# Expert layer of a two-block transformer: all first products computed in the choice phase and kept in DRAM, second products summed over all experts in PSUM

### What is the reference?

```python
def peer_ffn(xn, w_q, keys1, keys2, u_tab, v_tab):   # 512 x 1024, 8 heads, top 16
    q = (xt @ w_q).reshape(T, PEER_HEADS, 2, PEER_HALF)
    s1 = jnp.einsum('thd,kd->thk', q[:, :, 0], keys1)
    s2 = jnp.einsum('thd,kd->thk', q[:, :, 1], keys2)
    v1, i1 = lax.top_k(s1, PEER_TOPK)
    v2, i2 = lax.top_k(s2, PEER_TOPK)
    ...
    top, pos = lax.top_k(cand, PEER_TOPK)
    eidx = jnp.take_along_axis(cidx, pos, axis=-1)
    g = jax.nn.softmax(top.astype(jnp.float32), axis=-1).astype(xn.dtype)
    ...
    def chunk(args):
        xc, ec, gc = args
        a = jax.nn.gelu(jnp.einsum('td,thkd->thk', xc, u_tab[ec]), approximate=False)
        return jnp.einsum('thk,thkd->td', gc * a, v_tab[ec])
```

### Which lines change?

All 64 tiles of first products are made in the choice phase, spread over its 128 steps (24 pieces before them, 12 behind), and all 128 blocks of gelu results go to the scratch. The expert phase only reads gates and first products, multiplies and splits them, and makes the second product, whose sums stay in the eight PSUM banks over all 16 groups and are added into h once at the end. A tile of `peer_v` now holds 4 x 128 experts of one half group, where each half of the model width had two tiles in turn. The choice for the next 128 tokens is finished within the loop over the present ones, not between two loops. Blocks of old code that the listing above shows are left out below.

```diff
-AHEAD_FIRST = 20
-CHOICE_STEPS = 4
+AHEAD_FIRST, AHEAD_LAST = 24, 12
...
     ngroups = KEYS // ETG
-    for g in range(0, ngroups, 2):
+    for g in range(ngroups):
         up(g)
     for g in range(ngroups):
-        if g + 1 < ngroups and (g + 1) % 2:
-            up(g + 1)
-        for c in range(2):
-            add("peer_v", A["peer_v"], 512 * c, 512, (g * ETG * 128, (g + 1) * ETG * 128))
+        for u in range(2):
+            for c in range(2):
+                add("peer_v", A["peer_v"], 512 * c, 512, ((g * ETG + 4 * u) * 128, (g * ETG + 4 * u + 4) * 128))
...
         small = 3072 + 4 * 4096
-        self.act_b = [ar("act0", 2048, 512), ar("act1", 2560, 512), ar("act2", small, 512)]
         self.gring = ars("g_in", small + 512, 2048, 2)
-        self.aring = ars("a_in", 0, 1024, 2)
+        self.aring = [ar(f"a_in{j}", at, 1024) for j, at in enumerate((2048, small + 4608, 0, 1024))]
         self.pT, self.brow = ar("pT", small + 4096, 1024), ar("b_row", small + 3072, 1024)
...
+def ahead_steps(q):
+    n, quads = KEYS * 2 - AHEAD_FIRST - AHEAD_LAST, T // 4
+    return (q + 1) * n // quads - q * n // quads
...
     def ahead():
-        for g in range(0, KEYS // ETG, 2):
+        for g in range(KEYS // ETG):
             for u in range(ETG // 4):
                 yield from gemm(("pre", g, u), "peer_uT", 2, 512, m.X, False, among=LOW)
     work = ahead()
     key_scores(0)
     for _ in range(AHEAD_FIRST):
         next(work, None)
+    turn_choice(0)
     for t in range(NT):
-        turn_choice(t)
         if t + 1 < NT:
             key_scores(t + 1)
         for tb in range(P128 // TB * t, P128 // TB * (t + 1)):
...
                     ins = mm(bank[:, j * 128:(j + 1) * 128], oh2[:, j * 128:(j + 1) * 128], oh1[:, j * 128:(j + 1) * 128],
                              True, True)
                 ins.then_inc(*p.done("pe_gates", ("prod",) + key))
-                next(work, None)
+                for _ in range(ahead_steps(tb * (TB // 4) + q)):
+                    next(work)
+                if (tb * (TB // 4) + q) % 32 == TURN_AT and t + 1 < NT:
+                    turn_choice(t + 1)
+    p.mark(("end", "choice", "pe"))
     run(work)
-    p.mark(("end", "choice", "pe"))
-
-
-    def up(g):
-        if g % 2:
-            for u in range(ETG // 4):
-                run(gemm(("up", g, u), "peer_uT", 2, 512, m.X, False))
+    groups = KEYS // ETG
+    sums = [[psum.place((("down", c), t), ALL) for t in range(NT)] for c in range(2)]
     def down(g):
...
+        for u in range(2):
+            for c in range(2):
+                w, (wname, _, nk, n), (hi, lo) = tile[0], plan[tile[0]], m.wspl[tile[0] % 2]
+                assert wname == "peer_v", wname
+                tile[0] += 1
+                wh, wl = (x[:, 0:nk * n].rearrange("p (k n) -> p k n", k=nk) for x in (hi, lo))
+                end = g == groups - 1 and u == 1
+                p.wait_ge(("w_hi", w), ("w_lo", w))
+                for t in range(NT):
+                    bank, free = sums[c][t]
+                    bank = bank[:, :]
+                    if g == 0 and u == 0:
+                        p.wait_ge(*free)
+                    for k in range(nk):
+                        e = 4 * u + k
+                        p.wait_ge(("f_lo", g, e // 2 * 2))
+                        fh, fl = (f[:, e, t * 128:(t + 1) * 128] for f in m.F[g % 2])
+                        mm(bank, fh, wl[:, k, :], g == 0 and e == 0, False)
+                        mm(bank, fh, wh[:, k, :], False, False)
+                        ins = mm(bank, fl, wh[:, k, :], False, end and k == nk - 1)
+                    names = []
+                    if t == NT - 1:
+                        names = [("w_used", w)] + ([("f_used", g, u)] if c == 1 else [])
+                    if end:
+                        ins.then_inc(*p.done("pe_product", ("prod", ("down", c), t), *names))
+                    elif names:
+                        ins.then_inc(*p.done("pe_tile", *names))
+                    if end and c == 1 and t >= 2:
+                        turn(s.ple1, t - 2)
+    for g in range(groups):
+        if g == groups - 1:
             p.mark(("end", "peer", "pe"))
         down(g)
...
     iota4 = m.con[:, 128:256].unsqueeze(1).to_broadcast([P128, 4, 128])
-    choice = choose(0)
-    while next(choice, "exp") != "exp":
-        pass
-    for t in range(NT):
-        for _ in choice:
-            pass
+    def chosen(t):
         v.wait_ge(("prod", "selT", t))
         for j in range(3):
             ins = v.e.tensor_copy(m.selT[j][:, t * 128:(t + 1) * 128], psum["selT", t][:, j * 128:(j + 1) * 128])
         step(ins, ("read", "selT", t))
-        choice = choose(t + 1) if t + 1 < NT else iter(())
         v.wait_own()
+    for _ in choose(0):
+        pass
+    chosen(0)
+    for t in range(NT):
+        choice, held = choose(t + 1) if t + 1 < NT else iter(()), False
         for tb in range(P128 // TB * t, P128 // TB * (t + 1)):
             for q in range(TB // 4):
                 u, tt = tb * (TB // 4) + q, tb * TB + q * 4
...
                                   m.selT[1][:, tt:tt + 4].unsqueeze(2).to_broadcast([P128, 4, 128]),
                                   ALU.is_equal).then_inc(*v.done("dve_onehot", ("oh", tb, q)))
                 for _ in range(CHOICE_STEPS):
-                    next(choice, None)
+                    held = held or next(choice, None) == "exp"
+                if t + 1 < NT and u % 32 == GATE_AT:
+                    for _ in choice:
+                        pass
+                if t + 1 < NT and u % 32 == COPY_AT:
+                    chosen(t + 1)
     v.mark(("end", "choice", "dve"))
-    def up(g):
+    for g in range(KEYS // ETG):
+        if g == KEYS // ETG - 1:
+            v.mark(("end", "peer", "dve"))
         for u in range(ETG // 4):
-            gv = m.gring[(2 * g + u) % 2].rearrange("p (b i t) -> p b i t", i=4, t=TB)
+            gv = m.gring[u].rearrange("p (b i t) -> p b i t", i=4, t=TB)
             v.wait_ge(("g_in", g, u))
             for j in range(4):
...
+                a = m.aring[2 * u + j // 2][:, 512 * (j % 2):512 * (j % 2) + 512].rearrange("p (b t) -> p b t", t=TB)
+                v.wait_ge(("a_in", g, u, j // 2))
+                v.e.tensor_tensor(a, a, gv[:, :, j, :], ALU.mult).then_inc(
+                    *v.done("dve_gated", ("gated", g, u, j), *([("g_used", g, u)] if j == 3 else [])))
+    for c in range(2):
+        for t in range(NT):
+            add_h(("down", c), t)
+            if c == 1:
+                advance(s.ple1, t)
     def ple(name, R, done):
...
-        for g in range(0, KEYS // ETG, 2):
+        for g in range(KEYS // ETG):
             for u in range(ETG // 4):
                 for i in range(2):
                     for j in range(4):
...
         next(work, None)
+    gate_exp(0)
     for t in range(NT):
-        gate_exp(t)
         if t + 1 < NT:
             keys(t + 1)
...
                     *a.done("act_gates", ("read",) + key, *([("gates", tb)] if q == TB // 4 - 1 else [])))
-                next(work, None)
+                for _ in range(ahead_steps(tb * (TB // 4) + q)):
+                    next(work)
+                if (tb * (TB // 4) + q) % 32 == EXP_AT and t + 1 < NT:
+                    gate_exp(t + 1)
...
+    a.mark(("end", "choice", "act"))
+    def f_hi(g, u):
+        if g < KEYS // ETG:
+            for j in (0, 2):
+                a.wait_ge(("gated", g, u, j + 1), *([("f_used", g - 2, u)] if g >= 2 else ends("choice")))
+                a.e.activation(m.F[g % 2][0][:, 4 * u + j:4 * u + j + 2, :],
+                               m.aring[2 * u + j // 2].rearrange("p (e t) -> p e t", e=2), ACT.Copy).then_inc(
+                    *a.done("act_f_hi", ("f_hi", g, 4 * u + j)))
+    for _ in range(AHEAD_LAST - 4):
+        next(work)
+    f_hi(0, 0)
     for _ in work:
         pass
...
+    f_hi(0, 1)
+    for g in range(KEYS // ETG):
+        if g == KEYS // ETG - 1:
+            a.mark(("end", "peer", "act"))
+        for u in range(2):
+            weight()
+            f_hi(g + 1, u)
+            if g < KEYS // ETG - 1 or u == 0:
                 weight()
...
+    for t in range(NT):
+        advance(s.ple1, t)
     def ple(name, R, begin, done, held):
...
     weights(6)
     g_.mark(("end", "peer_q", "pool"))
-    weights(2 * (ETG // 4) * (KEYS // ETG // 2))
+    def f_lo(g, u):
+        if g < KEYS // ETG:
+            for j in (0, 2):
+                k = 4 * u + j
+                g_.wait_ge(("f_hi", g, k))
+                low(m.F[g % 2][1][:, k:k + 2, :], m.aring[2 * u + j // 2].rearrange("p (e t) -> p e t", e=2),
+                    m.F[g % 2][0][:, k:k + 2, :], ("f_lo", g, k))
+    weights(KEYS // 2 - 1)
     g_.mark(("end", "choice", "pool"))
-
-    def up(g):
-        fh, fl = m.F[g % 2]
-        for u in range(ETG // 4):
-            if g % 2:
+    f_lo(0, 0)
+    weight()
+    f_lo(0, 1)
+    for g in range(KEYS // ETG):
+        if g == KEYS // ETG - 1:
```

(129 more changed lines are left out.)

### What does the profiler show before the change?

One profiled execution on the slowest core, in us unless ns is written; L12 is line 12 of the kernel. 1 busy time (PEld: TensorE's weight loads), 2 busy tenths in 40 slices (PEclk: granted clock), 3 DMA queues, 4 the chain that ended last, 5 costly groups with the idle time before them and its releaser, 6 DMA issues.

```text
span 4266.2 us, 41996 instructions
## 1 busy us (share of the span) xinstructions
PE 3726.1 (87%) x16496; PEld 2975.8 (70%) x16496; DVE 1900.0 (45%) x4018; ACT 1334.6 (31%) x1782; POOL 1437.9 (34%) x435
## 2 busy tenths in 40 slices
PE   6898898897899999999986769789997878879998
PEld 5676777786677787778775656568875755568885
DVE  3354589997232222222225773432224674442213
ACT  3354244444222222222233322132223232123222
POOL 2201322222454555455532310035542210025542
PEclk9899999998999999999998875889998875889999
DMA  3100233443535434443421210013221210012231
GB/s 111 46 31 31 72 137 145 145 174 136 179 119 156 138 121 128 148 138 119 135 87 34 84 40 0 10 60 99 89 89 49 70 50 10 1 50 97 91 104 50
DMA packets 230360, 381.08 MB, mean 89 GB/s; under 512 B 11154, under 2 KB 79122, under 8 KB 228116
## 3 DMA queue, kind: packets, MB, share of 16 engines
q1 hardware_dynamic: 230164, 378.40, 27.0%
HBM read 325.94 MB, written 52.43 MB: 89 GB/s over the span
## 4 chain that ended last, share of the span: by engine, by line
PE 62%; DVE 21%; ACT 7%; POOL 5%; issue 3%; DMA 2%; SPq 0%; DVEq 0%; ACTq 0%; POOLq 0%
PE bank L441 59%; POOL w_lo L2096 4%; PE bank L444 3%; DVE oh L1247 2%; ACT w_hi L1617 2%; DVE act L1265 2%; DVE relu L1521 2%; DVE stat L1468 1%; DVE x_lo L915 1%; POOL f_lo L2100 1%; DVE qk L1422 1%; DMA a_in<-a_scratch 1%; DMA w_raw<-peer_uT_dram 1%; DVE oh L1249 1%; ACT rows L1632 1%
## 5 line engine op out<-in xcount | busy, mean ns | idle before, releaser
L2096 POOL TENSOR_TENSOR w_lo<-w_raw,w_hi 128x2048 fp32r<-128x2048 f32 (+4 forms) x268 | 1185.9, 4426 | 2505.4 <-ACT w_hi L1617 2505.4
L1617 ACT ACTIVATE w_hi<-w_raw 128x2048 fp32r<-128x2048 f32 (+4 forms) x268 | 491.8, 1837 | 1389.8 <-PE bank L441 1240.8
L441 PE MATMUL bank<-x_lo,w_hi 128*128 128x512 f32 x1728 | 692.6, 401 | 88.6 <-POOL w_lo L2096 62.0
L441 PE MATMUL bank<-x_hi,w_hi 128*128 128x512 f32 x1728 | 679.9, 393 | 0.0
L441 PE MATMUL bank<-x_hi,w_lo 128*128 128x512 f32 x1728 | 678.7, 393 | 0.0
L441 PE MATMUL bank<-w_lo,f_hi 128*128 128x512 f32 x1584 | 629.0, 397 | 39.1 <-POOL w_lo L2096 39.1
L441 PE MATMUL bank<-w_hi,f_hi 128*128 128x512 f32 x1584 | 626.3, 395 | 0.0
L441 PE MATMUL bank<-w_hi,f_lo 128*128 128x512 f32 x1584 | 626.1, 395 | 0.0
L968 DVE TENSOR_TENSOR h<-bank,h 128x512 f32<-128x512 f32 x216 | 148.0, 690 | 877.9 <-PE bank L441 877.9
L441 PEld LDWEIGHTS bank<-x_lo,w_hi 128*128 128x128 f32 x1728 | 329.5, 191 | 164.5 <-issue 99.6
L441 PE MATMUL bank<-w_lo,x_hi 128*128 128x512 f32 (+2 forms) x816 | 333.6, 409 | 75.9 <-DVE x_lo L915 49.2
(11 more groups left out here) (295 smaller groups left out, 4479.1 us busy)
## 6 DMA issues: line engine op xcount, KB each, us to landing
w_raw<-peer_uT_dram SPq DMA_DIRECT2D x64, 1024.0 KB, 6.4
w_raw<-peer_v_dram SPq DMA_DIRECT2D x64, 1024.0 KB, 5.1
w_raw<-w_ff_dram SPq DMA_DIRECT2D x64, 1024.0 KB, 5.2
g_scratch<-gates SPq DMA_DIRECT2D x16, 2048.0 KB, 6.3
g_in<-g_scratch SPq DMA_DIRECT2D x32, 1024.0 KB, 9.4
w_raw<-w_in_dram SPq DMA_DIRECT2D x28, 1024.0 KB, 5.1
a_scratch<-ahead SPq DMA_DIRECT2D x64, 256.0 KB, 2.1
a_in<-a_scratch SPq DMA_DIRECT2D x32, 512.0 KB, 5.7
```

Of the source, the lines that this page charges most:

```text
L441: return p.e.matmul(out, lhsT, rhs, start=start, stop=stop)
L1617: a.e.activation(m.wspl[w % 2][0][:, 0:nk * n], m.wraw[w % 2][:, 0:nk * n], ACT.Copy).then_inc(*a.done("act_w_hi", ("w_hi", w)))
L2096: g_.e.tensor_tensor(lo, m.wraw[w % 2][:, 0:nk * n], hi.bitcast(F32), ALU.subtract).then_inc(*g_.done("pool_w_lo", ("w_lo", w)))
```

### What were the times without the change?

| | |
|---|---|
| time, median of 3 | 4261.26 us (4259.08 to 4263.93) |
| profiled execution | 4268.1 us, span 4266.2 us |
| TensorE busy | 3726.1 us, 87% of the span |
| VectorE, ScalarE, GpSimd busy | 1900.0, 1334.6, 1437.9 us |
| chain that ended last | TensorE 62%, VectorE 21%, ScalarE 7%, GpSimd 5% |
| granted TensorE clock, mean | 0.909 of full speed |

### Faster or slower?

The kernel now needs 1.4% less time.

The changed kernel took 4202.29 us (median of four, 4193.81 to 4209.49), where the kernel before took 4260.8 us (median of four; the table above has the first three): a ratio of 0.9861, 95% interval 0.9839 to 0.9883. It is 59 us faster. The prediction was 4166 us, within 4110 to 4225 us, so 95 us faster.

The account below looks back on a forecast made before the run. The prediction took TensorE to bind both phases, its work unchanged, with some 140 us idle to win and about 45 us of that remaining: 4261 - 95 = 4166 us, between 4110 and 4225 us.

Parts of the forecast that it names:

- its 140 us of idle time: Choice and expert phases: TensorE idle for some 140 of its 1715 us, the most the change can win.
- nearly all of the 91 us of idle time in the choice phase: Choice phase: with 64 tiles instead of 32, TensorE always has a product, VectorE's work is hidden, nearly all 91 us go.
- the gain in the expert phase: Expert phase: 49 us of TensorE idle; the gain is smaller than in the choice phase, since scratch reads double.
- The reason given: Choice phase: 64 tiles instead of 32 keep TensorE supplied with products and hide VectorE's one-hot operands and picking of experts.
- 45 us of idle time: About 45 us remain: the start of the expert phase, fetching gates and products, and weights a little late.
- The way to a slower kernel: Expert phase: serial loads, 31 us against about 21 us of products per half group; kernel some 4450 us; slower 0.06.

### Why was the prediction right in direction and in range, and too high in size?

**What bounds it.** The prediction took TensorE as the limit of both phases, its work as unchanged, and its 140 us of idle time as all that could be won. The first two held, the third didn't. The change took 59 us (4260.8 to 4202.29 us), and 47.5 us of them are idle time in the trace: 139.9 us before, 92.4 us after, over the choice and expert phases. Another 10.5 us are TensorE's busy time for the same products (1575.06 to 1564.58 us): the granted clock over the two phases rose from 0.94 and 0.98 to 0.96 and 1.00. With the weight loads put ahead of the stores besides, the busy time fell to 1543.57 us, 31.5 us below the kernel before, and the kernel took 4112.86 us, 147 us less than before. In the trace the clock fell to its lower level, 0.50 for some 3.4 us, behind waits of 1.83, 2.74 and 3.62 us, so a wait that goes can give back more than its idle time; that the clock explains all of the busy time saved is read from the rows and wasn't tried by itself.

**Main cause of the gain.** First products moved out of the expert phase, where TensorE's idle time fell from 43.7 to 2.5 us. With the moved products and the sums in PSUM alone, and the old order of the choice kept, the kernel took 4218.84 us, 41 us less than before. With the additions into h after every group put back it took 4196.93 us against 4202.29 us, so the long sums are no part of it. The new shape of the `peer_v` tiles and the added buffers came with the moved products and weren't tried apart. With the new order of the choice alone, without moved products, it took 4289.32 us, 30 us more than before. In the changed kernel the new order is worth 17 us, and once the weights come in time nothing that can be told (4121.57 us without it, 4112.86 us with it).

**The step that failed: where the idle time goes.** The prediction said that nearly all of the 91 us of idle time in the choice phase go, and that the gain in the expert phase is smaller. It was the other way round, and that the time still fell within the range is in part luck: what the choice phase didn't give, the expert phase and the clock gave in part. Cut at the first second product, TensorE's idle time in the choice phase went from 96.2 us to 89.9 us, and in the expert phase from 43.7 us to 2.5 us. The reason given, that TensorE always has a product to run and VectorE's work is hidden, was right as far as it went: TensorE's waits for one-hot operands and for the choice fell from 62.0 to 17.5 us. But a product to run needs its weights, and the prediction left out what delivers them. The main cause of the shortfall is that SyncE's queue issued the load of a weight tile behind the stores of the four results before it, each of which waits for TensorE and the gelu. The gelu and the last store's issue (0.9 us), the load (7.5 us), the hi part (1.9 us) and the lo part (4.6 us) then come to 15 us, more than the 13 us or so that TensorE has to do meanwhile, one tile and the one-hot products beside it. It waited 32 times, for 66.0 us. With nothing changed but the load put ahead of the stores, the kernel took 4112.86 us, 89 us less, and no such wait was left. That is more than 66.0 us, since the choice phase lost 58.5 us of idle time and 24.5 us of busy time (891.08 to 866.57 us, granted clock 0.96 to 0.98).

The Trainium skill, page "DMA: Bandwidth & Descriptors", section "Rules for kernel authors", has the rule: "Issue the DMA early, do compute, wait on its semaphore late". These runs agree, by 89 us. The page gives a fixed setup cost as the reason; here the load stood behind stores that waited for results, for 10.69 us in the stretch shown.

**Why it was hidden in the profile before.** The same order of stores and load stood in the kernel before and cost nothing there: with the load moved in that kernel it took 4255.07 us against 4258.29 us, a ratio of 0.9992 (0.9982 to 1.0002). Between the boundaries of the token blocks the tiles came no more slowly there: two loads left about every 29 us (at 719.65 and 748.81 us, say), much as after (at 644.07 and 672.31 us, say). But beside two tiles TensorE then had the one-hot products of eight steps, and was busy for all of the 29 us from 720 to 749 us; the chain just fitted in, with 6.4 us of waits for lo parts in the whole choice phase up to 1100 us. The changed kernel puts 55 tiles into the 128 steps, so that two tiles have between four and five steps beside them: from 644 to 672 us TensorE was busy for 25.39 of 28 us. Before, then after (the length and TensorE's busy time come first, the granted clock third from the end):

```profile
720.00:749.00 29.00, 29.00 (x161) 25.13 (x160) 27.51 (x96) 14.51 (x14) 9.23 (x2) 1.00 0.50 182
644.00:672.00 28.00, 25.39 (x133) 21.62 (x132) 24.45 (x62) 10.28 (x10) 9.12 (x2) 1.00 0.35 113
```

Where the load was moved in the kernel before, the 6.4 us of waits went, and the waits for one-hot operands rose from 31.3 to 41.6 us instead: VectorE set the pace of the steps there.

**The term that was mis-sized.** The prediction left 45 us of idle time, "weights that come a little late" among them, and looked for these in the expert phase. 92.4 us were left, 66.0 us of them for late weights, and in the choice phase. The gain in the expert phase was taken too low: the 44 us there went almost wholly. Before, TensorE waited there 43.7 us in 14 waits for lo parts, which GpSimd makes in one program with the lo parts of fresh first products. After, it waits 0.6 us for lo parts of weights. That it is this sharing of GpSimd's program is read from the two traces and wasn't tried by itself; that it isn't the sums in PSUM is shown by the run with the additions put back (4196.93 us).

**The way to a slower kernel** was that the loads of a half group land one after the other, 31 us against 21 us of products. It didn't happen. TensorE is busy for 673.5 of 676 us in the expert phase, with the DMA engines 62% busy at 195 GB/s.

### What carries over to other kernels?

When work is packed more densely onto an engine that binds, look not only at what it waited for before, but at every supply chain that so far fit into the slack; add up its links and compare them with the new time for one tile. A load that shares a queue with stores should stand ahead of every store that waits for results of the tile before: here a wait of 10.69 us in the queue held up the loads behind it. That was worth 89 us where TensorE had too little else to do beside a tile, and nothing that can be told in the kernel before. And an idle engine's gaps can change their cause without changing their sum: compare who waited for whom, phase by phase, before calling a phase unchanged.

### What did the runs show of the hardware that was not expected?

How long a load of 1 MB takes depended on what ran beside it more than on how busy the DMA engines were on average. With the load put ahead of the stores the median landing of `peer_u` fell from 8.7 to 5.8 us, while the DMA engines moved the same bytes in less time (44% busy against 40%). Taken load by load from the traces, from 620 to 1300 us: in the changed kernel 28 loads that overlapped another load, and no store of gates, took 8.9 us in the median, and four that had neither beside them 6.1 us. With the load moved, 30 with neither took 5.6 us, and 17 that overlapped a 2 MB store of gates and another load 10.7 us.

In the expert phase the products stand slightly further apart when sums run over all experts than when they start anew with each group. Both traces hold all 3072 products of the phase; the lines are one of the three kinds, the changed kernel first, then the one with sums of one group (first and last start in us):

```profile
L446 PE MATMUL bank<-w_hi,f_lo x1024: 388/391/632, 1436.5 to 2148.1; 128*128 128x512 f32 x171
L446 PE MATMUL bank<-w_hi,f_lo x1024: 388/389/628, 1434.4 to 2136.8; 128*128 128x512 f32 x171
```

The same products take 711.6 us in the one and 702.4 us in the other, 9 us less, and in the timeline from 1700 us on they start 0.230 us apart against 0.227 us, at a granted clock of 1.00 in both. The times of the two kernels don't differ beyond their intervals, and the kernel before, which also starts anew with each group, has products 0.233 us apart in the same stretch of its trace. So that the long sums are the reason isn't shown; the cause is open.
